# C's tokens pooled ahead of the projection, and B's keys with hi and lo stacked: one edit of a hybrid decoder layer

## The chip, the cores and the metric

One Trainium2 chip, all 8 cores, one launch. Every core runs the same program on its own 64 of the 512 tokens (keys and values of A and B are computed on every core). The metric is the device time of the slowest core, in microseconds.

## The reference

```python
h = rms_norm(x, norm_g); z = h @ w_in            # x: 512 x 1024, one layer
aq, ak, av, ag, bq, bkv, bbg, bg, cu, cg, mg = split(z)
# A: two softmax maps per head, w = p0 - lam * p1, out = w @ va, rms_norm, * silu(ag), @ w_branch[0]
# B: compressed (csc), selected and window attention, gated by sigmoid(bbg), * silu(bg), @ w_branch[1]
# C: trailing means of cu over windows 2, 4, 8, 16 (one per group of 128 channels), minus cu:
means[g] = (cs[t + 1] - cs[max(t + 1 - w, 0)]) / count
pooled = means - ug;  y = einsum('bsgc,gcd->bsgd', pooled, c_w) * c_scale;  yc = (y * silu(cg)) @ w_branch[2]
x = x + (g0 * ya + g1 * yb + g2 * yc) @ w_out    # g = sigmoid(mg)
```

## The kernel before

All work is a list of steps, SCHEDULE, written out by hand. Each of PE, ACT, DVE and POOL walks the same list in order and does its own part of a step, and semaphores order the engines; so a step that waits holds up what is behind it on its engine alone. A second list, STREAM, is the order in which SP loads the weights, 1 MB an item, into a ring of 7 slots and later 2 more. SP goes in order too: an item is loaded once the item that held its slot is used (L456 to L476).

The steps, in rough order. `x k` and `split sw k` make hi and lo parts of the input (times norm_g) and of B's key and value weights; `kv sw k` multiplies them, three matmuls a product (12 a step, L1094 on). `own bq.0` and such are the core's own 64 tokens times a weight item (`own_piece`): L1031 for aq, bq, ag, bg, cg, L1036 for ph, L1087 for the mg's. `bbg`, `osum` and `sums` are small matmuls, `consts` DVE's constants, `ssq`/`ssum` the sums of squares. `kd`, `ks`, `kn`, `ktr`, `ktd` copy, norm and transpose keys: ACT squares, DVE reduces (L827), POOL takes the power (L502, L503), DVE multiplies (L834), PE transposes, ACT and DVE write hi and lo. `qs`, `qn`, `qtr`, `qtd` are the same for queries. `cmp` and `ph`, `xb`, `phi2`, `kctr`, `csc`, `cps`, `cpt` are the compressed branch. `sc u`, `mx u`, `ps u`, `pt u`, `ptd u` are scores, maximum and exp, scale, transpose and its drain for 12 units: 0 to 3 are A's, 4 to 7 B's selected (S), 8 to 11 B's window (W). B's eight share one bank of PSUM, so `sc` waits for the exp before it. The causal mask is a fourth matmul on PE (L1210). `pv` are B's value products. `wx` (L1255) multiplies A's weights with x; `av` (L1050) brings it through the value weights; `wb`, `merge`, `mtr`, `wo` are the branch and output projections. All transposes of `TR_KINDS` share one bank (`tr_bank`), freed in the order of the list.

Around the change:
- C: `own cu.0/1` (L1040) multiply 80 of the core's tokens (16 of halo) by cu's 512 columns, 8 f32 matmuls of 512. ACT drains them to U with the norm factor (L680); `pool` (L1263) multiplies U with a band matrix that takes mean minus token, ACT drains it to pT, and `cw` (L1269) applies c_w. cu is late in the list, between csc and pool.
- B's scores: `three` (L1095 to L1097) adds Q_hi K_hi, Q_hi K_lo and Q_lo K_hi. Queries of the two groups lie in two halves of the partitions, zeros elsewhere; a unit is one head of each group.
- X (compressed blocks, written by DVE and POOL in `xb`) is read by `ph`. xn, the input for `wx`, is loaded by ACT's queue in step `xn`, into the bytes of hT.

## Time and profile before

| | us |
|---|---|
| runs of the kernel before, median of 3 | 202.55 (202.19 to 203.41) |
| the profiled execution, device time | 202.77 |
| its span, slowest core (6 of 0 to 7) | 201.2 |
| PE busy in that span | 192.4 |

A span goes from a core's first to its last instruction; the device time also holds 1.57 us around it. An f32 matmul shows as two records in the trace, an fp32r or bf16 one as one. The chain's durations are the steps from one matmul to the next; a matmul's own record is longer, as matmuls overlap.

### The profile page before, as it was taken

The numbers are of one execution on the slowest core, as the hardware profiler recorded it, in microseconds if no ns is written. First come the engines' busy times: TensorE is split into PE (matmuls) and PEld (weight loads), VectorE is DVE, ScalarE is ACT, GpSimd is POOL, SyncE is SP. The second block draws the span as 40 slices with busy tenths as digits, with TensorE's granted clock in tenths as the row PEclk, the third lists the DMA queues.
The fourth block names the chain that finished last, engine by engine and source line by source line (L and its number), as shares of the span: only waits on it lengthen the run. The fifth ranks groups of instructions, "written<-read, shape, count | busy, mean of one in ns | idle before, by whom it ended". The sixth has DMA issues, their size and how long they took to land.

```text
span 201.2 us, 3595 instructions; the slowest of 8 cores (199.7 to 201.2 us)
## 1 busy us (share of the span) xinstructions
PE 192.4 (96%) x1154; PEld 129.5 (64%) x1154; DVE 81.3 (40%) x169; ACT 68.7 (34%) x145; POOL 32.5 (16%) x53
## 2 busy tenths in 40 slices
...
DMA packets 8258, 53.51 MB, mean 266 GB/s; under 512 B 944, under 2 KB 1200, under 8 KB 2224
## 3 DMA queue, kind: packets, MB, share of 16 engines
...
q8 instruction: 10, 0.16, 0.3%
...
## 4 chain that ended last, share of the span: by engine, by line
PE 80%; DMA 11%; SPq 2%; issue 2%; ACT 1%; DVE 1%; POOL 0%; DVEq 0%; ACTq 0%; POOLq 0%
PE PS L1087 11%; DMA ring<-wst 11%; PE PS L1031 8%; PE PS L1095 8%; PE PS L1097 8%; PE PS L1096 8%; PE PS L1255 7%; PE PS L1103 4%; PE PS L1063 4%; PE PS L1036 4%; PE PS L1040 3%; PE PS L1225 2%; PE PS L1238 2%; PE PS L1050 2%; PE PS L1070 2%; PE PS L1081 2%
## 5 line engine op out<-in xcount | busy, mean ns | idle before, releaser
L1031 PE MATMUL PS<-ring,ho 128*64 128x256 f32 x160 | 19.0, 384 | 2.3 <-DMA ring<-wst 1.8
L1087 PE MATMUL PS<-ring,ho 128*64 128x512 f32 x88 | 21.0, 601 | 0.0
L1095 PE MATMUL PS<-kv_hi,hT_hi 128*128 128x512 f32 x48 | 20.5, 426 | 0.0
L502 POOL TENSOR_SCALAR st<-st 128x4 f32<-128x4 f32 (+3 forms) x12 | 3.2, 267 | 105.9 <-DVE st L827 63.1
L1096 PE MATMUL PS<-kv_lo,hT_hi 128*128 128x512 f32 x48 | 19.6, 409 | 0.0
L1097 PE MATMUL PS<-kv_hi,hT_lo 128*128 128x512 f32 x48 | 19.6, 409 | 0.0
L690 ACT ACTIVATE Pr<-PS,st 128x512 f32<-128x512 f32 x12 | 8.2, 688 | 29.3 <-DVE st L911 19.9
L1031 PEld LDWEIGHTS PS<-ring,ho 128*64 128x64 f32 x160 | 11.4, 136 | 9.2 <-issue 5.1
L503 POOL TENSOR_TENSOR st<-st,half_pow 128x4 f32<-128x4 f32 (+3 forms) x12 | 14.0, 1168 | 1.8
L1255 PE MATMUL PS<-WT,xn_sb 128*128 128x256 f32 x64 | 14.1, 381 | 0.0
L1255 PEld LDWEIGHTS PS<-WT,xn_sb 128*128 128x128 f32 x64 | 12.1, 190 | 2.4 <-issue 0.8
L911 DVE TENSOR_REDUCE st<-PS 128x1 f32<-128x512 f32 x12 | 8.3, 689 | 12.7 <-PE PS L1210 12.3
L759 DVE TENSOR_TENSOR kv_lo<-ring,kv_hi 128x512 fp32r<-128x512 f32 x12 | 8.1, 690 | 11.2 <-ACT kv_hi L583 11.1
L1087 PEld LDWEIGHTS PS<-ring,ho 128*64 128x64 f32 x88 | 5.6, 136 | 8.7 <-issue 8.3
L1097 PEld LDWEIGHTS PS<-kv_hi,hT_lo 128*128 128x128 f32 x48 | 9.4, 196 | 2.3
L1095 PEld LDWEIGHTS PS<-kv_hi,hT_hi 128*128 128x128 f32 x48 | 9.5, 198 | 2.0
L1096 PEld LDWEIGHTS PS<-kv_lo,hT_hi 128*128 128x128 f32 x48 | 9.3, 194 | 2.1
L765 DVE SCALAR_TENSOR_TENSOR hT_lo<-head,hT_hi 128x512 fp32r<-128x512 f32 x8 | 6.0, 750 | 10.8 <-ACT hT_hi L573 10.8
L624 ACT ACTIVATE PHT<-PS,head 128x256 f32<-128x256 f32 x8 | 3.8, 474 | 14.7 <-PE PS L1255 14.7
L827 DVE TENSOR_REDUCE st<-sqk 128x4 f32<-128x256 f32 (+1 forms) x10 | 5.2, 523 | 8.8 <-ACT sqk L616 8.7
L573 ACT ACTIVATE hT_hi<-head 128x512 fp32r<-128x512 f32 x8 | 5.8, 719 | 7.7 <-DMA head<-xs_a 3.6
L926 DVE TENSOR_REDUCE st<-sqk 128x2 f32<-128x256 f32 x1 | 0.4, 420 | 19.7 <-ACT sqk L636 19.7
...
## 6 DMA issues: line engine op xcount, KB each, us to landing
ring<-wst SPq DMA_DIRECT2D x39, 1024.0 KB, 13.9
more<-wst SPq DMA_DIRECT2D x4, 1024.0 KB, 13.4
head<-xs_b SPq DMA_DIRECT2D x2, 1024.0 KB, 13.3
xn_sb<-xn ACTq DMA_DIRECT2D x2, 1024.0 KB, 15.2
...
```

What stands on the lines that cost most here:

```text
L503: return pool.tensor_tensor(dst, dst, half_pow[0:dst.shape[0], :].broadcast_to(list(dst.shape)), ALU.pow)
L690: act.activation(Pr[:, n % 2, :], map_bank(a), ACT.Exp, bias=negmax[:, n % 2:n % 2 + 1], accum_out=rowsum[:, n % 2:n % 2 + 1]).then_inc(ex ...
L759: return dve.tensor_tensor(dst, src, hi.bitcast(F32), ALU.subtract)
L911: dve.tensor_reduce(negmax[:, n % 2:n % 2 + 1], map_bank(a), AX.X, ALU.max, negate=True).then_inc(maxed, 1)
L1031: ins = pe.matmul(bank[rows_(m), 0:HB], ho[:, k, HALO:QH], w[:, o:o + HB], start=k == 0, stop=k == NK - 1)
L1036: ins = pe.matmul(bank[rows_(m), 0:HID], X[:, l, m, :], w[:, o:o + HID], start=l == 0, stop=l == LP - 1)
L1063: ins = pe.matmul(half_bank(c, i)[rows_(n), :], oT[int(c[2])][:, k, :], wk[:, o:o + HB], start=k == 0, stop=k == 3)
L1087: ins = pe.matmul(bank[rows_(n), :], ho[:, k, HALO:QH], w[:, o:o + BW], start=k == 0, stop=k == NK - 1)
L1095: pe.matmul(o, s[0], m[0], start=start, stop=False)
L1096: pe.matmul(o, s[0], m[1], start=False, stop=False)
L1097: return pe.matmul(o, s[1], m[0], start=False, stop=stop)
L1255: ins = pe.matmul(wx_bank(a), xn[:, t, a * P:(a + 1) * P], WT[:, t, :, :].rearrange("p h q -> p (h q)"), start=t == 0, stop=t == NT - 1)
```

## The change

hr, the own tokens with the norm factor of each token (`odiag`, `orow`: a matmul that spreads the factors over the partitions, and a DVE product), is pooled by POOL in four `hpool` steps: the window of 2w is the sum of two windows of w, then times 1/count (inv, loaded by ACT's queue), then minus the token. The result hp (in X's bytes, until `cu.1` is done) is what cu's weights are multiplied with: each group of 128 columns with its own pooled tokens. U is then already pooled, and `ctr` transposes it for cw; `pool` goes. B's keys lie as one tile KB with hi in one half of the partitions and lo in the other; queries stand twice, and a unit is two heads of one group; so `both` takes two matmuls where `three` took three. kctr's KC likewise. The bbg columns and pv's columns follow the units. Both lists are new.

```diff
-STREAM = """sw.0 sw.1 bq.0 bq.1 ag.0 ag.1 aq.0 cmp.0 aq.1 bg.0 bg.1 ak.0 cg.0 cg.1 ak.1 mg0.0 mg0.1 mg0.2 ph.0 mg0.3 ph.1 ph.2 ph.3 mg1.0
-    mg1.1 mg1.2 mg1.3 cu.0 cu.1 mg2.0 mg2.1 mg2.2 mg2.3 av.0 av.1 wb2.0 wb2.1 wb1.0 wb0.0 wb1.1 wb0.1 wo.0 wo.1 wo.2 wo.3""".split()
+STREAM = """sw.0 sw.1 bq.0 bq.1 aq.0 ag.0 cmp.0 aq.1 ag.1 bg.0 bg.1 cg.0 ak.0 cg.1 cu.0 mg0.0 cu.1 mg0.1 mg0.2 mg0.3 ph.0 ak.1 ph.1 ph.2
+    ph.3 mg1.0 mg1.1 mg1.2 mg1.3 mg2.0 mg2.1 mg2.2 mg2.3 av.0 av.1 wb2.0 wb2.1 wb1.0 wb0.0 wb1.1 wb0.1 wo.0 wo.1 wo.2 wo.3""".split()
...
-    x 0, split sw 0, x 1, split sw 1, x 2, split sw 2, kv sw 0, split sw 3, x 3, x 4, kv sw 1, split sw 4, split sw 5, x 5, x 6, kv sw 2,
-    split sw 6, x 7, ssq 0, kv sw 3, split sw 7, kv sw 4, ssum 0, kv sw 5, ownh, own bq.0, own bq.1, ssum 1, ssq 1, osum, bbg, consts, sums,
-    kv sw 6, qs bq, drain bbg, kv sw 7, kd sw 0, ks sw 0, own ag.0, qn bq, kd sw 1, ks sw 1, kn sw 0, kd sw 2, kd sw 3, qtr bq, ks sw 2,
-    qtd bq, own ag.1, split cmp 0, own aq.0, kn sw 1, ks sw 3, ktr sw 0, kn sw 2, own aq.1, own bg.0, kn sw 3, drain ag, ktd sw 0, ktr sw 1,
-    rdiag, split cmp 1, cmp 0, split cmp 2, split cmp 3, ktd sw 1, qs aq, sc 4, rrow, qn aq, gates, mx 4, split ak 0, own bg.1, qtr aq, ps 4,
-    cmp 1, cmp 2, split ak 1, cmp 3, sc 5, own cg.0, pt 4, gate ag, drain bg, kv ak 0, split ak 2, sc 6, qtd aq, cmpd 0, cmpd 1, gate bg,
-    own cg.1, own mg0.0, mx 5, ps 5, pt 5, split ak 3, kv ak 1, ptd 4, mx 6, split ak 4, sc 7, ptd 5, ps 6, xb 0, pt 6, drain cg, own mg0.1,
-    ptd 6, gtr bg, mx 7, split ak 5, gate cg, kv ak 2, xb 1, sc 8, kv ak 3, own mg0.2, ps 7, mx 8, split ak 6, own ph.0, pt 7, own mg0.3,
-    sc 9, kv ak 4, sc 10, split ak 7, ps 8, mx 9, drain mg0, ptd 7, ps 9, pt 8, mx 10, pv 0, own ph.1, sc 11, ps 10, kv ak 5, pt 9, own ph.2,
-    ptd 8, mx 11, pt 10, ptd 9, own ph.3, ps 11, pt 11, ptd 10, drain ph, kv ak 6, ptd 11, kv ak 7, kd ak 0, ks ak 0, kd ak 1, own mg1.0,
-    kd ak 2, htr, drain pv0, own mg1.1, ks ak 1, late, phi2, kd ak 3, pv 1, own mg1.2, kn ak 0, kctr, own mg1.3, ktr ak 0, kn ak 1, drain mg1,
-    ks ak 2, ktr ak 1, ktd ak 0, xn, csc, kn ak 2, ktd ak 1, own cu.0, ktr ak 2, ks ak 3, cps, own cu.1, kn ak 3, drain pv1, ktd ak 2,
-    ktr ak 3, drain cu, cpt, ktd ak 3, pool, drain pool, pv 2, gtr cg, drain pv2, cw, sc 0, mx 0, sc 1, mx 1, drain cw, sc 2, own mg2.0, ps 0,
-    own mg2.1, pt 0, mx 2, ps 1, ptd 0, sc 3, pt 1, ps 2, mx 3, pt 2, own mg2.2, ps 3, ptd 1, pt 3, ptd 2, own mg2.3, ptd 3, wx 0, wxd 0,
-    wx 1, wxd 1, wx 2, wxd 2, wx 3, drain mg2, wx 4, wx 5, wxd 3, wx 6, wxd 4, wx 7, wxd 5, wxd 6, wxd 7, own av.0, own av.1, oas, oan,
-    own wb2.0, own wb2.1, otr, otd, merge 2, own wb1.0, own wb0.0, merge1 0, merge0 0, own wb1.1, mtr 0, merge1 1, own wb0.1, merge0 1,
-    own wo.0, mtr 1, own wo.1, own wo.2, final 0, own wo.3, final 1
+    x 0, split sw 0, x 1, split sw 1, x 2, split sw 2, split sw 3, split sw 4, kv sw 0, x 3, split sw 5, kv sw 1, x 4, x 5, x 6, kv sw 2,
+    split sw 6, kv sw 3, kv sw 4, kv sw 5, x 7, ssq 0, ownh, kv sw 6, consts, ssum 0, own bq.0, ssum 1, osum, ssq 1, bbg, split sw 7, sums,
+    own bq.1, qs bq, kv sw 7, kd sw 0, odiag, rdiag, kd sw 1, ks sw 0, kd sw 2, qn bq, ks sw 1, orow, own aq.0, drain bbg, ks sw 2, kn sw 0,
+    qtr bq, own ag.0, own aq.1, split cmp 0, kn sw 1, kd sw 3, ks sw 3, qtd bq, split cmp 1, ktr sw 0, gates, qs aq, cmp 0, own ag.1, kn sw 2,
+    kn sw 3, ktd sw 0, ktr sw 1, split cmp 2, split cmp 3, ktd sw 1, cmp 1, cmp 2, qn aq, drain ag, rrow, sc 4, hpool 0, own bg.0, own bg.1,
+    qtr aq, hpool 1, gate ag, sc 5, hpool 2, mx 4, cmp 3, split ak 0, drain bg, own cg.0, ps 4, own cg.1, hpool 3, kv ak 0, mx 5, cmpd 0,
+    cmpd 1, qtd aq, sc 6, split ak 1, pt 4, own cu.0, mx 6, ps 5, kv ak 1, split ak 2, sc 7, split ak 3, own mg0.0, own cu.1, pt 5, ps 6,
+    drain cg, ptd 4, ptd 5, kv ak 2, kv ak 3, gate bg, xb 0, sc 8, mx 7, ps 7, gtr bg, own mg0.1, pt 6, xb 1, own mg0.2, mx 8, ptd 6, pt 7,
+    ps 8, own mg0.3, sc 9, drain cu, ptd 7, own ph.0, drain mg0, pt 8, split ak 4, mx 9, pv 0, ps 9, sc 10, mx 10, kv ak 4, sc 11, split ak 5,
+    split ak 6, own ph.1, pt 9, ps 10, own ph.2, split ak 7, pt 10, gate cg, own ph.3, ptd 8, ptd 9, drain ph, ptd 10, kv ak 5, kv ak 6,
+    kv ak 7, mx 11, kd ak 0, kd ak 1, htr, own mg1.0, drain pv0, ps 11, kd ak 2, ks ak 0, pt 11, ptd 11, late, ks ak 1, own mg1.1, kn ak 0,
+    kn ak 1, kd ak 3, phi2, own mg1.2, ks ak 2, pv 1, ks ak 3, kctr, csc, drain pv1, ktr ak 0, ktr ak 1, kn ak 2, gtr cg, cps, kn ak 3,
+    ktd ak 0, own mg1.3, ktd ak 1, ktr ak 2, ktd ak 2, drain mg1, cpt, ktr ak 3, pv 2, ktd ak 3, drain pv2, ctr, xn, sc 0, sc 1, mx 0, sc 2,
+    sc 3, mx 1, ps 0, own mg2.0, pt 0, cw, own mg2.1, ps 1, mx 2, ps 2, pt 1, pt 2, ptd 0, own mg2.2, own mg2.3, drain cw, ptd 1, ptd 2, mx 3,
+    ps 3, pt 3, ptd 3, wx 0, wx 1, wx 2, wx 3, wxd 0, wx 4, wx 5, wxd 1, wxd 2, wx 6, drain mg2, wxd 3, wxd 4, wxd 5, wxd 6, wx 7, wxd 7,
+    own av.0, own av.1, oas, own wb2.0, oan, own wb2.1, otr, merge 2, otd, own wb1.0, merge1 0, own wb0.0, own wb1.1, merge0 0, mtr 0,
+    own wb0.1, merge1 1, own wo.0, merge0 1, mtr 1, own wo.1, own wo.2, final 0, final 1, own wo.3
...
+        hp = sb("hp", [P, 4, NK, Q], F32, early)
...
+        def rows_of(n):
+            return slice(n * DK, (n + 1) * DK)
+        def keys_of(n, g, t):
+            return KB[rows_of(n), :, g, 2 * t * P:2 * (t + 1) * P].rearrange("p b (t s) -> p t b s", t=2)
+        def queries_of(q, n, g):
+            return q[rows_of(n), AH + 2 * g:AH + 2 * g + 2, :]
...
-                    elif c in ("av", "wb1"):
+                    elif c in ("av", "cu", "wb1"):
...
+                elif kind == "hpool":
+                    hs = [sqo[:, :, :], xoh[:, :, :]]
+                    if a == 0:
+                        pool.wait_ge(hr_done, 1)
+                        pool.wait_ge(inv_in, 16)
+                        pool.wait_ge(ssum_done, 2)
+                        pool.wait_ge(lo_done, unit("sw", 3) + 1)
+                    w, was = WINDOWS[a], hr if a == 0 else hs[(a - 1) % 2]
+                    now = hs[a % 2]
+                    link(pool.tensor_tensor(now[:, :, w - 1:QH], was[:, :, w - 1:QH], was[:, :, w // 2 - 1:QH - w // 2], ALU.add))
+                    link(pool.tensor_tensor(hp[:, a, :, :], now[:, :, HALO:QH], inv[:, a, :].unsqueeze(1).broadcast_to([P, NK, Q]), ALU.mult))
+                    pool.tensor_tensor(hp[:, a, :, :], hp[:, a, :, :], hr[:, :, HALO:QH], ALU.subtract).then_inc(hp_done, 1)
+                    pool.wait_ge(hp_done, a + 1)
...
+                        wait_own(pool, "cu.1")
...
+                    act.dma_start(inv[:, :, :].rearrange("p g t -> p (g t)"), late_in[:, 4 * P:4 * P + 4 * Q]).then_inc(inv_in, 16)
...
+                        for g in range(G):
+                            ins = act.activation(keys_of(g, g, t), tr_bank[rows_of(g), :].rearrange("p (t b s) -> p t b s", t=2, b=2), ACT.Copy)
+                        ins.then_inc(tr_hi, 1)
...
-                        act.activation(U[:, :], own_bank(a)[0:QH, :], ACT.Copy, scale=r80[0:QH, :]).then_inc(u_done, 1)
-                    elif a == "pool":
-                        wait_made(act, a)
-                        act.activation(pT[:, :, :].rearrange("p g t -> p (g t)"), own_bank(a)[:, 0:4 * Q], ACT.Copy).then_inc(pT_done, 1)
+                        act.activation(U[:, :], own_bank(a)[:, 0:HB], ACT.Copy).then_inc(u_done, 1)
...
+                elif kind == "ctr":
+                    wait_tr_made(act, step)
+                    free_tr(act.activation(four(pT[:, :, :]), halves(tr_bank), ACT.Copy))
...
+                elif kind == "odiag":
+                    dve.wait_ge(ro_done, 1)
+                    dve.tensor_scalar(d80[0:QH, :], ident[0:QH, 0:QH], r80[0:QH, :], None, ALU.mult).then_inc(odiag_done, 1)
+                elif kind == "orow":
+                    wait_tr_made(dve, step)
+                    dve.wait_ge(ho_done, 1)
+                    ins = dve.tensor_tensor(hr[:, :, :], ho[:, :, :], tr_bank[:, 0:QH].unsqueeze(1).broadcast_to([P, NK, QH]), ALU.mult)
+                    free_tr(ins)
+                    wait_tr_drained(dve, step)
+                    dve.sem_inc(hr_done, 1)
...
+                            ins = low(keys_of(1 - g, g, t), tr_bank[rows_of(g), :].rearrange("p (t b s) -> p t b s", t=2, b=2), keys_of(g, g, t))
...
+                        wait_own(dve, "cu.1")
...
-                    for k in range(4 * i, 4 * i + 4):
-                        o = (k % 4) * BW
-                        ins = pe.matmul(bank[0:QH, :], ho[:, k, :], w[:, o:o + BW], start=k == 0, stop=k == NK - 1)
+                    wait_loaded(pe, "cu.0")
+                    wait_loaded(pe, "cu.1")
+                    pe.wait_ge(hp_done, 4)
+                    for k in range(NK):
+                        wk = slot_view(slot_of(f"cu.{k // 4}"))
+                        for m in range(2):
+                            g = 2 * m + i
+                            o = (k % 4) * BW + g * P
+                            ins = pe.matmul(bank[rows_(m), i * P:(i + 1) * P], hp[:, g, k, :], wk[:, o:o + P], start=k == 0, stop=k == NK - 1)
...
+            def both(o, u, k, stop):
+                pe.matmul(o, Q_hi[:, u, :], k, start=True, stop=False)
+                return pe.matmul(o, Q_lo[:, u, :], k, start=False, stop=stop)
...
-                    k = [v[:, uk, :] for v in ((KA_hi, KA_lo) if u == "A" else (KB_hi, KB_lo))]
-                    three(map_bank(a), (Q_hi[:, uq, :], Q_lo[:, uq, :]), k, True, False)
+                    if u == "A":
+                        three(map_bank(a), (Q_hi[:, uq, :], Q_lo[:, uq, :]), (KA_hi[:, uk, :], KA_lo[:, uk, :]), True, False)
+                    else:
+                        both(map_bank(a), uq, KB[:, uk, (uq - AH) // 2, :], False)
...
-                        three(o, (Q_hi[:, AH + u, :], Q_lo[:, AH + u, :]), (KC_hi[:, :], KC_lo[:, :]), True, False)
+                        both(o, AH + u, KC[:, u // 2, :], False)
...
-                elif kind == "pool":
-                    bank = small_bank("pool")
+                elif kind == "orow":
+                    pe.wait_ge(odiag_done, 1)
+                    wait_tr_free(pe, step)
+                    pe.matmul(tr_bank[:, 0:QH], ones[0:QH, :], d80[0:QH, :], start=True, stop=True).then_inc(tr_made, 1)
+                elif kind == "ctr":
                     pe.wait_ge(u_done, 1)
-                    pe.wait_ge(late_done, 16)
-                    for g in range(4):
-                        ins = pe.matmul(bank[:, g * Q:(g + 1) * Q], U[:, g * P:(g + 1) * P], band[0:QH, g * Q:(g + 1) * Q], start=True, stop=True)
-                    ins.then_inc(small_made, 1)
+                    wait_tr_drained(pe, ("pt", W0 + HPG - 1))
+                    transposes(step, blocks(U, 2))
                 elif kind == "cw":
                     bank = small_bank("cw")
-                    pe.wait_ge(pT_done, 1)
+                    wait_tr_drained(pe, ("ctr", 0))
```

## Rows read from the trace of the kernel before

**Rows 1.** The page's head: span, and PE's busy time, share and instructions.
```profile
span 201.2 us, 3595 instructions; the slowest of 8 cores (199.7 to 201.2 us)
...
PE 192.4 (96%) x1154; PEld 129.5 (64%) x1154; DVE 81.3 (40%) x169; ACT 68.7 (34%) x145; POOL 32.5 (16%) x53
```

**Rows 2.** All cores: span and mean granted clock, two of eight.
```profile
core 0: 200.6 us, clock 1.000
...
core 6: 201.2 us, clock 0.991
```

**Rows 3.** The chain that ended last: start, us, what; ten of its pieces.
```profile
34.76 0.43 PE PS L1095
...
40.61 1.95 PE PS L1031 x16
...
67.17 0.23 PE PS L1210
...
120.82 1.87 PE PS L1087 x8
...
134.25 3.49 PE PS L1040 x8
...
138.18 3.45 PE PS L1040 x8
...
142.64 1.08 PE PS L1263 x8
...
144.30 0.37 PE PS L1103 x2
...
160.90 14.01 PE PS L1255 x64
174.91 3.67 PE PS L1050 x64
```

**Rows 4.** The same chain, window 118 to 148 us: csc, U, cw, first sc.
```profile
132.85 0.11 PE PS L1096
...
142.40 0.24 issue
...
144.67 0.97 PE PS L1269 x8
145.64 0.29 PE PS L1095
```

**Rows 5.** PE's timeline, 24 to 34 us: start, us, line, operation, [idle before].
```profile
25.89 1.95 PE L1031 MATMUL PS<-ring,ho 128*64 128x256 f32 x16 [1.38 <-DMA ring<-wst]
28.26 1.95 PE L1031 MATMUL PS<-ring,ho 128*64 128x256 f32 x16 [0.43 <-DMA ring<-wst]
```

**Rows 6.** POOL's timeline, 22 to 29 us, with DVE at work beside it.
```profile
22.32 1.26 POOL L510 TENSOR_TENSOR ho<-misc_sb,head 128x640 f32<-128x640 f32 x1 [16.23 <-DMA misc_sb<-misc]
...
27.05 0.32 POOL L515 TENSOR_TENSOR sso<-sqo 128x64 f32<-128x64 f32 x1
27.33 1.30 POOL L516 TENSOR_TENSOR sso<-sqo 128x64 f32<-128x64 f32 x1
```

**Rows 7.** Busy time of PE, PEld, DVE, ACT, POOL in 121 to 145 us.
```profile
121.00:145.00 24.00, 23.52 (x130) 12.08 (x127) 10.38 (x24) 10.19 (x28) 8.92 (x11) 1.00 0.96 306
```

**Rows 8.** Groups by shape: busy us, mean ns of one.
```profile
L503 POOL TENSOR_TENSOR st<-st,half_pow 128x8 f32<-128x8 f32 x4 | 6.6, 1643 | 0.6
...
L834 DVE TENSOR_TENSOR kn<-kn,st 128x512 f32<-128x512 f32 x4 | 2.8, 689 | 1.6 <-POOL st L503 1.3 <-DVE T L963 0.3
...
L438 POOL TENSOR_TENSOR X<-T,head 128x496 f32<-128x496 f32 x2 | 2.6, 1298 | 15.5 <-ACT T L725 15.5
...
L708 ACT ACTIVATE T<-PS 32x128 f32<-32x128 f32 x4 | 1.1, 269 | 0.0
```

**Rows 9.** DMA issues at 30.4 and at 133.5 us: KB, us to landing.
```profile
ring<-wst SPq DMA_DIRECT2D x1, 1024.0 KB, 10.5
...
xn_sb<-xn ACTq DMA_DIRECT2D x1, 1024.0 KB, 18.3
```

More of the change, by code:

```diff
@@ L92, in hybrid_trunk @@
         c = {"own": lambda: chunk_of(s[1]), "pv": lambda: f"pv{s[1]}"}.get(s[0], lambda: s[0])()
-        if s[0] in ("own", "bbg", "pv", "pool", "cw") and c not in chunks:
+        if s[0] in ("own", "bbg", "pv", "cw") and c not in chunks:
             chunks.append(c)
-    SMALL = [c for c in chunks if c in ("bbg", "pool", "cw") or c[:2] == "pv"]
+    SMALL = [c for c in chunks if c in ("bbg", "cw") or c[:2] == "pv"]
     TANHS = [s[1] for s in steps if s[0] == "drain" and s[1] in ("ag", "bg", "cg", "ph")]
```

97 lines of the change are left out of this document (51 added, 46 removed).

## The prediction

> **What bounds the kernel now.** I read the page's head first: PE is busy 192.4 of 201.2 us [rows 1]. Next the cores: they lie close together, and the slowest had a granted clock of 0.991 where others had 1.000 [rows 2]. The reader is to see that no core stands out, so one core's chain can stand for all. Then the chain that ended last [rows 3, 4]. From 28 us on it is PE's own matmuls nearly without a break. The reader is to see each piece start where the last ended, and the few breaks: 1.38 and 0.43 us for bq's weights [rows 5], and one wait on ACT's U (142.40, 0.24 us of it "issue") [rows 4]. So time is gained by taking matmuls off PE, as long as no chain through ACT, DVE and POOL takes PE's place. In 121 to 145 us, where cu stood, PE is busy 23.5 of 24 us, and DVE 10.4, ACT 10.2, POOL 8.9 [rows 7]. That work stays almost whole while PE's shrinks by a third. This is where I look for what is late next.
>
> **What leaves PE.**
> - cu: two pieces of 3.49 and 3.45 us, 6.94 in all [rows 3]. The new form is 32 matmuls of 64 tokens by 128 columns, two side by side, over 8 k: exactly av's form, which takes 3.67 us (64 records, two a matmul) [rows 3]. Saves 3.27.
> - S and W scores: 8 units lose one 512-wide matmul of 0.233 us each (a slot of that width is 0.23) [rows 3]. Saves 1.87. The mask stays.
> - csc: 4 units lose one of 0.11 [rows 4]: 0.45.
> - pool, 1.08, goes [rows 3]; ctr, two transposes, comes at 0.37 (gtr's row) [rows 3]: 0.71. The drain of U stood bare between cu and pool; with U ready long before, its wait of about 0.5 goes.
> - orow is new: one small f32 matmul, two records. A record of pool's was 1.08/8 [rows 3], so 0.27; it lies in a wait (below). Bounds: 0 to 0.6.
> - pv only reorders columns: nothing. The memset of fewer Q columns on POOL lies before 28 us, where DMA is awaited.
>
> Sum 6.8 us. A gain at the start comes beside it.
>
> **The start.** Before, the third own piece starts at 40.61 [rows 3]. After: kv sw 5 ends near 24.5, and kv sw 6 (12 x 0.233 = 2.8) now fills the wait for bq. In ACT's queue x 3 now stands behind split sw 4, which waits for the first xs_b's data, so kv sw 3 begins some 0.8 late and kv sw 6 ends near 28.1. bq.0 (1.95, rows 5) ends 30.0; osum and bbg about 1.5, sums 1.0, bq.1 1.95: 34.4. Then qn bq is awaited: a square, a reduce, a power and a product with their hops, some 3.1. aq.0 starts at 37.5, 3.1 us earlier. kv sw 7 and orow are hidden there. Part of this is a half clock: from 34 to 37 us slots were 0.43 instead of 0.23 [rows 3], 1.2 GHz instead of 2.4, after PE had waited for bq and run very small matmuls; that is 1.6 us, on cores such as this one [rows 2]. Bounds 1.5 to 4. aq.1 is now wanted at 41.5; its load is the first that waits for the freed slot: issued 30.4, landed 10.5 later, 40.9 [rows 9]. I allow 0.3, at worst 1.5.
>
> **hpool and cu on their new place.** POOL runs 12 operations (4 adds of 520 to 632 columns, 8 others of 512) once qs aq's power is done, near 47.6. The nearest rows are 1.26 us for 640 columns and 1.30 for 496 in a spread pattern [rows 6, 8]. I take the dearer rate, 2.6 ns a column: 16.9 us, and 0.15 between two. Beside DVE the same 64 columns took 1.30 instead of 0.32 [rows 6], 0.98 more. With half the operations met by DVE that is 6 us, and since most meetings are partial I take 4: POOL ends near 70.3 (bounds 64 and 78). PE comes to cu.0, by its order and the durations above, near 72.2 (from aq.0: four more own pieces before cmp 3, cmp in 4 x 2.8, rrow, three sc, cg, kv ak 0). cu.1's weights wait for bg.0's slot (59) and land near 70. So both are just in time. Queued behind hpool on POOL are only xb's two halves, which also wait for cu.1, since hp lies in X's bytes; PE wants X only at ph.0, some 16 us after cu.1, against 2.6 us of work. DVE's xb 0 waits for cu.1 as well, and behind it in its queue stands mx 7, whose score unit must be free for sc 8, 6 us later. It fits. hr, the inv transfer (128 KB on ACT's queue, taken out of late), the doubled drains of ktr sw and the four of qtr bq cost ACT and DVE about 3 us in 38 to 50 us, where PE has kv work before it: nothing.
>
> Row and rule on this: the row just named shows POOL's operation slowed fourfold while DVE ran. The Trainium skill, "SBUF — State Buffer", section "SBUF: two separate sides", says that GpSimd and a Vector operation with two SBUF inputs hold one port pair by turns, and that the one that comes second is blocked for the other's whole length. The trace of before agrees in that one stretch. The rule speaks against putting twelve POOL operations beside DVE's splits and products: by it every meeting costs in full, and the fourth rival below is its result, 204.1; with partial meetings it is the 198.0 of the sum.
>
> **The stage from kv ak 7 to sc 0.** Call kv ak 7's end K (before 120.82) [rows 3]. sc 0 started at 145.64 [rows 4], 24.8 later. PE's work in it after: 24.82 - 6.94 (cu) - 0.45 - 0.71 - 0.5 - 0.97 (cw, moved behind sc 3) [rows 4] + 0.59 (pt 11, moved in) = 15.8 us. The chain of the other engines: POOL's power for a k tile is 1.64 and 0.27 before it, four of them [rows 8]. ks ak 1 ends K+5.2. phi2's power stands next in POOL's queue and needs PE's phi2, behind two mg1 pieces and pt 11: K+6.0; ACT, POOL, DVE: K+8.5. Only then DVE reduces tiles 2 and 3, and POOL ends them at K+11.4 and K+13.7. Meanwhile PE transposes kctr at K+9.8 and, with nothing between, waits about 1.1 for its two drains before csc. DVE does csc, kn 2, cps and then kn 3 (0.69, rows 8), until K+16.2; ktr ak 3 on PE ends K+17.0. ACT has gtr cg's four, ktd 0 to 2, drain mg1, and then cpt's four of 0.27 [rows 8], until K+18.15; pv 2 waits for them: K+18.4 to 19.0. ctr, ACT's ktd 3 and DVE's low of it: sc 0 at K+19.85. So PE waits 4.0 us here: what stood bare before (U) is replaced by cpt's drain and kn 3. Bounds: 0 and 6.
>
> **sc 0 to wx 0.** Before 160.90 - 145.64 = 15.26 [rows 3, 4]. After: cw's 0.97 more, and pt 3 is now the last work before wx 0, where mg2.3 stood between. ptd 3 (0.42 and two hops) is bare: about 1.0. Sum 17.25. xn is issued after ctr, at sc 0's start; it landed 18.3 us after issue with the weights' queue full beside it [rows 9]. The weights are further ahead by then, as cu's slots are freed some 60 us earlier and PE waits in K's stage while they land, so I take 10 to 14: hidden.
>
> **The sum.** aq.0 at 37.5. From there to K before: 120.82 - 40.61 = 80.2; + 3.67 (cu moved in) - 1.87 - 0.59 (pt 11) + 0.3 = 81.7: K = 119.2. sc 0 at 139.05, wx 0 at 156.3. From wx 0 on nothing changes: 201.2 - 160.9 = 40.3. Span 196.6. The profiled execution took 202.77 with span 201.2, 1.57 around it: 198.2, which is 4.6 less than 202.77. That execution is 0.2 over the median of 202.55, so I predict 198.0.
>
> **The rivals.**
> - PE stays the bound in K's stage: for it, its share of 96%; against it, the chain just followed. The 4.0 go: 194.0. Chance 0.22.
> - xn lands late: as before, 18.3 after sc 0's start, 1.1 after wx 0 could begin: 199.1. For it, its later issue; against, an emptier queue. Chance 0.12.
> - The transfers are the bound, so that less PE work brings nothing: for it, DMA's share of 0.96 in 121 to 145 us [rows 7]; against, PE's waits on weights are 1.81 us in all [rows 5], and cu moved forward lets ak.1 and what follows load sooner. 202.5. Chance 0.09.
> - hpool is late, the side on which it is slower: if DVE meets every operation, 16.9 + 12 x (0.15 + 0.98) = 30.5 us from 47.6, 78.1, and cu.0 starts 6.1 after its turn: 204.1. It costs from POOL's end at 72.2 on, and eats the whole gain from 76.8. For it, rows 6; against, DVE is busy about half of that time. Chance 0.14 for a delay over 2 us, 0.06 for 6.5 or more, the doubled drains taken with it.
> - The forecast: 0.43.
>
> A measurement of this kernel tells about 1% from no change, 200.5 to 204.6. Faster by over 1%: 0.43 + 0.22 + 0.12 and a little of the hpool case: 0.78. Within 1%: 0.16. Slower: 0.06. Eight in ten: from 194.5 (PE the bound, a little kept) to 202.5 (no gain).
>
> **What would show it.** cu's line at 3.7 us near 72 to 76 us; eight 0.233 slots fewer; aq.0 near 37.5; POOL's twelve operations ending before cu.0; PE idle before csc, pv 2 and sc 0, some 4 us together, and about 1 before wx 0; no wait on xn. I am wrong if cu.0's wait names POOL, if K's stage shows no PE idle, or if PE waits on weights after 45 us.

## The result and the profile after

The changed kernel took 203.74 us (median of 16 runs) and the kernel before, run beside it, 202.65 (16 runs): a ratio of 1.0047, 95% interval 1.0031 to 1.0064. It is slower by half a per cent where 198.0 us, 2.2% less, was predicted, and it lies outside the range of 194.5 to 202.5. Single cores were granted a clock of 0.81 for a long stretch in some executions of several kernels, the two of this case among them; that is why cores are compared below at equal mean clock, and why some medians stand far above their cores' spans.

The page's head of the changed kernel, then three of its cores. PE's busy time fell by 2.8 us from [rows 1], and no core has the 1.000 that core 0 had in [rows 2]. The two belong together, as a matmul at a lower clock is busy for longer: between two cores at full clock, core 7 of before (190.9) and core 3 of e13_bank (185.2, the changed kernel's work in a slightly other order), it fell by 5.7. Of the predicted 6.8, 0.5 was a wait, and orow's two records take 0.3 back, so the matmuls left PE about as predicted. What did not follow is the span.

```profile
span 202.3 us, 3712 instructions; the slowest of 8 cores (199.5 to 202.3 us)
...
PE 189.6 (94%) x1186; PEld 128.7 (64%) x1186; DVE 88.7 (44%) x174; ACT 70.0 (35%) x148; POOL 48.3 (24%) x65
```

```profile
core 1: 199.5 us, clock 0.989
...
core 4: 202.3 us, clock 0.981
...
core 7: 202.3 us, clock 0.983
```

The chain that ended last on core 4, the pieces that answer to [rows 3, 4]: start, us, what.

```profile
34.17 3.53 PE PS L1084 x16
...
76.04 1.90 PE PS L1100 x32
...
83.48 1.75 PE PS L1100 x32
...
124.36 1.87 PE PS L1147 x8
...
143.35 0.76 PE PS L1155
144.11 0.43 PE PS L1156
...
161.85 14.05 PE PS L1322 x64
175.90 3.67 PE PS L1110 x64
```

cu is L1100: 1.90 and 1.75 us, 3.65 for the 6.94 of before. What the reader is to see first is the 3.53 us of bq.1: the same sixteen products took 1.95 in [rows 5]. They run at 1.2 GHz: the granted clock is 0.76 and 0.82 in the two windows from 32 to 40 us, and such a stretch at half the clock is called a dip below. The scores of sc 0 at 143.35 do too: 0.43 a slot, where 0.23 is full speed.

PE's timeline of the changed kernel around the third own piece: start, us, line, operation, [idle before].

```profile
33.14 1.02 PE L1195 MATMUL PS<-ones,rall 128*128 128x2 f32 x8 [0.76 <-DVEq L845]
34.10 3.60 PE L1084 MATMUL PS<-ring,ho 128*64 128x256 f32 x16
40.53 0.34 PE L1328 MATMUL PS<-d,ones 80*128 80x80 f32 x2
41.67 1.95 PE L1084 MATMUL PS<-ring,ho 128*64 128x256 f32 x16 [0.80 <-DVEq L894]
```

The same view behind K, and ahead of wx 0. These are the waits that the prediction listed (kctr's drains, kn 3, cpt's drain, sc 0, ptd 3), with one ahead of cpt besides.

```profile
134.49 0.25 PE L1161 MATMUL PS<-KC,Q_hi 128*128 128x32 f32 x1 [0.78 <-DVE KC L797]
140.00 0.30 PE L1168 MATMUL PS<-ident,T 128*128 128x128 f32 x1 [0.70 <-DVEq L1025]
140.74 0.63 PE L1250 MATMUL PS<-ident,kn 128*128 128x128 f32 x4 [0.44 <-DVE kn L882]
141.70 0.65 PE L1310 MATMUL PS<-T 128*64 128x256 f32 x4 [0.33 <-ACT T L747]
143.35 0.76 PE L1155 MATMUL PS<-KA_hi,Q_hi 128*128 128x512 f32 x1 [0.62 <-ACT pT L732]
161.85 1.32 PE L1322 MATMUL PS<-WT,xn_sb 128*128 128x256 f32 x5 [0.79 <-DVE WT L926]
```

POOL's first and last operation on the pooled tokens; PE wants them at 76.04. Beside DVE the twelve cost 1.2 to 1.7 us each, where the row of [rows 6] with 640 columns has 1.26.

```profile
51.65 1.24 POOL L569 TENSOR_TENSOR sqo<-hr 128x632 f32<-128x632 f32 x1 [0.39 <-POOL st L520]
...
68.11 1.27 POOL L571 TENSOR_TENSOR hp<-hp,hr 128x512 f32<-128x512 f32 x1
```

Most of a meeting is paid by DVE instead. POOL's operations at 57.80 and 59.23 us, DVE's two gate products beside them, and the same two products in the kernel before, core 6, with POOL's new work absent:

```profile
57.80 1.30 POOL L570 TENSOR_TENSOR hp<-misc_sb,inv 128x512 f32<-128x512 f32 x1
59.23 1.27 POOL L571 TENSOR_TENSOR hp<-hp,hr 128x512 f32<-128x512 f32 x1
```

```profile
58.20 1.17 DVE L936 SCALAR_TENSOR_TENSOR zag<-th,zag 128x256 f32<-128x256 f32 x1 [0.27 <-DVE zqa L896]
59.48 1.31 DVE L939 TENSOR_TENSOR zag<-zag,subln 128x256 f32<-128x256 f32 x1
```

```profile
62.42 0.42 DVE L882 SCALAR_TENSOR_TENSOR zag<-th,zag 128x256 f32<-128x256 f32 x1
62.95 0.42 DVE L885 TENSOR_TENSOR zag<-zag,subln 128x256 f32<-128x256 f32 x1
```

Each of DVE's two starts second and ends 0.3 us behind POOL's: 1.17 and 1.31 us for 0.42. That agrees with what the prediction cites from the Trainium skill, the blocking for the other's whole length, but on DVE's side. DVE's splits that read one input from PSUM, KB at 51.30 and 55.20, kept their 0.69 us each beside POOL.

The starts of four steps and the span, in us; K is the end of kv ak 7. "Full" is a core whose mean clock is 1.000 in the profile: core 7 of before, and core 2 of e10_fillK, which has the changed kernel's order to the last step (only waits are filled).

| | before, core 6 | predicted | after, core 4 | before, full | after's order, full |
|---|---|---|---|---|---|
| third own piece | 40.61 | 37.5 | 41.67 | 39.11 | 39.52 |
| K | 120.8 | 119.2 | 124.0 | 119.2 | 121.9 |
| sc 0 | 145.64 | 139.05 | 143.35 | 143.95 | 141.19 |
| wx 0 | 160.90 | 156.3 | 161.85 | 159.31 | 158.15 |
| span | 201.2 | 196.6 | 202.3 | 199.7 | 198.6 |

So the span missed by 5.7 us, of which 2.0 is there at full clock (198.6 against 196.6), and 2.0 are there at the third own piece already (39.52 against 37.5). The other 3.7 come with the clock: 2.15 up to the third piece (41.67 - 39.52) and 1.54 between sc 0 and wx 0 (18.50 - 16.96). Core 7, at 202.3 us too, has no dip at sc 0, but one of double length at the start.

### The profile page after: what moved, and what is told of

Its sections match the earlier page's. It is cut to its first block, busy times and chain, and to the rows that moved or that the text cites. A ratio compares the mean times of both kernels' runs of the same rounds, so it can differ in the third digit from the quotient of the medians.

```text
span 202.3 us, 3712 instructions; the slowest of 8 cores (199.5 to 202.3 us)
## 1 busy us (share of the span) xinstructions
PE 189.6 (94%) x1186; PEld 128.7 (64%) x1186; DVE 88.7 (44%) x174; ACT 70.0 (35%) x148; POOL 48.3 (24%) x65
## 4 chain that ended last, share of the span: by engine, by line
PE 73%; DVE 8%; DMA 6%; issue 4%; ACT 4%; SPq 1%; POOL 0%; DVEq 0%; ACTq 0%; POOLq 0%
PE PS L1147 11%; PE PS L1322 7%; PE PS L1155 7%; PE PS L1157 6%; PE PS L1156 6%; PE PS L1084 6%; DMA head<-xs_b 6%; PE PS L1168 4%; PE PS L1089 4%; PE PS L1123 4%; PE PS L1292 2%; PE PS L1110 2%; PE PS L1100 2%; PE PS L1130 2%; PE PS L1305 2%
## 5 line engine op out<-in xcount | busy, mean ns | idle before, releaser
L519 POOL TENSOR_SCALAR st<-st 128x4 f32<-128x4 f32 (+3 forms) x12 | 4.4, 368 | 86.5 <-DVE st L980 42.5
L1084 PE MATMUL PS<-ring,ho 128*64 128x256 f32 x160 | 20.5, 408 | 0.8 <-DVEq L894 0.8
L1155 PE MATMUL PS<-kv_hi,hT_hi 128*128 128x512 f32 x48 | 19.7, 410 | 0.0
L1157 PE MATMUL PS<-kv_hi,hT_lo 128*128 128x512 f32 x48 | 19.0, 395 | 0.0
L1156 PE MATMUL PS<-kv_lo,hT_hi 128*128 128x512 f32 x48 | 19.0, 395 | 0.0
L726 ACT ACTIVATE Pr<-PS,st 128x512 f32<-128x512 f32 x12 | 8.3, 688 | 27.9 <-DVE st L965 22.7
L797 DVE TENSOR_TENSOR kv_lo<-ring,kv_hi 128x512 fp32r<-128x512 f32 x12 | 9.2, 783 | 7.9 <-ACT kv_hi L615 7.8
L1155 PEld LDWEIGHTS PS<-kv_hi,hT_hi 128*128 128x128 f32 x48 | 9.0, 188 | 3.5 <-issue 1.6
L1089 PE MATMUL PS<-ring,X 128*64 128x256 f32 x64 | 7.8, 385 | 0.0
```

Of the source, the lines that this page charges most:

```text
L726: act.activation(Pr[:, n % 2, :], map_bank(a), ACT.Exp, bias=negmax[:, n % 2:n % 2 + 1], accum_out=rowsum[:, n % 2:n % 2 + 1]).then_inc(ex ...
L797: return dve.tensor_tensor(dst, src, hi.bitcast(F32), ALU.subtract)
L1084: ins = pe.matmul(bank[rows_(m), 0:HB], ho[:, k, HALO:QH], w[:, o:o + HB], start=k == 0, stop=k == NK - 1)
L1089: ins = pe.matmul(bank[rows_(m), 0:HID], X[:, l, m, :], w[:, o:o + HID], start=l == 0, stop=l == LP - 1)
L1155: pe.matmul(o, s[0], m[0], start=start, stop=False)
L1156: pe.matmul(o, s[0], m[1], start=False, stop=False)
```

## The experiments

All times of cores are means over all executions of a kernel at that clock. "Full" is 0.996 or more, "0.99" 0.985 to 0.995, "0.98" 0.978 to 0.984, and a half-clock dip of some 3.4 us lowers the mean by about 0.0085. The experiments ran on several chips. The kernel before ran beside each: full 199.7 on three of them (136 cores) and 199.6 on the one of e13 to e16 (53), 0.99 200.8. The changed kernel: no core full, 0.99 200.0 (52 cores), 0.98 201.6 (64). So at equal clock, 0.99, the changed kernel is 0.8 us faster.

**e1_keys: the stacked keys alone, in the old order.**

```
kernel before + KB, KC, keys_of, queries_of, both(...), columns of pv and bbg; SCHEDULE, STREAM, cu, pool as before
```

> The kernel before with one part alone: B's and the pooled keys with stacked halves, scores of two products instead of three, and the gate's and pv's columns that go with them; cu, pool and the order stay as before. If the parts are sound and the order lost them, this gains what the prediction took off PE for it: 8 x 0.233 + 0.45 = 2.3 us, of which 0.5 may stay behind K, so 200.2 to 200.9 us against 202.6 (ratio 0.988 to 0.992). If the chip gives nothing back for less work on PE here (a transfer or another engine sets the pace), the ratio is 0.998 or more.

Median 225.54, most executions with a pair of cores at 0.81; full cores 200.3 us (23 of them). The sum was wrong here: 2.3 us less on PE, and the core isn't faster but 0.6 slower. PE's timeline of core 1, and the copies' groups in 38 to 56 us, of this kernel and then of core 0 of before:

```profile
46.12 0.63 PE L1129 MATMUL PS<-ident,kn 128*128 128x128 f32 x4 [1.72 <-DVE kn L855]
...
54.76 0.47 PE L1122 MATMUL PS<-KB,Q_hi 128*128 128x512 f32 x1 [0.81 <-DVE KB L776]
```

```profile
L776 DVE TENSOR_TENSOR KB<-PS,KB 64x512 fp32r<-64x512 f32 x4 | 2.8, 689 | 0.1
...
L776 DVE TENSOR_TENSOR Q_lo<-PS,Q_hi 64x256 fp32r<-64x256 f32 x4 | 1.7, 423 | 1.8 <-ACT Q_hi L670 1.7
```

```profile
L759 DVE TENSOR_TENSOR KB_lo<-PS,KB_hi 128x512 fp32r<-128x512 f32 x2 | 1.4, 686 | 0.0
...
L759 DVE TENSOR_TENSOR Q_lo<-PS,Q_hi 64x256 fp32r<-64x256 f32 x2 | 0.8, 422 | 1.0 <-ACT Q_hi L653 1.0
```

64 x 512 takes 689 ns and 128 x 512 takes 686: a copy cut in two by partitions costs twice. DVE gets 1.4 + 0.9 us more, ScalarE as much, and this stretch is on their chain. The Trainium skill, "VectorE: DVE Perf Modes", section "The TRN2 errata", counts a fixed part and the elements of the free dimension, by which 64 and 128 partitions cost the same. The trace agrees.

**e9_keysfill: the same with own aq.1 in the longer wait.**

```
- ks sw 3, ktr sw 0, kn sw 2, own aq.1, own bg.0
+ ks sw 3, own aq.1, ktr sw 0, kn sw 2, own bg.0
```

> The first try (the kernel before with the stacked keys alone) with one step moved: own aq.1 ahead of ktr sw 0, where PE waited 1.72 us for DVE's kn because the queries' and keys' halves now take twice as many instructions on DVE and ScalarE. On cores at full clock the first try had the same milestones as the kernel before (K at 119.9 us in both, the end 0.6 later): if that wait and the one of 0.81 ahead of sc 4 ate the 2.3 us, a core at full clock now spans 198.5 to 199 instead of 199.6, and far fewer than 26 of 64 cores fall to the low clock of 0.81 from about 50 us on. If the small parts' instructions on DVE are what paces the stretch, the wait moves to the next transposes and the span stays at 200.

204.35 us, ratio 1.0088 (1.0060 to 1.0116), full cores 200.3: the second theory. The wait went to the next transposes: on core 1 PE waits 1.92 us for KB at 50.85. No core of 32 fell to 0.81, in e1_keys, on another chip, 26 of 64 did.

**e15_nokeys: the changed kernel without the stacked keys.**

```
changed kernel, its SCHEDULE and STREAM, with three products per score and the keys' halves as before
```

> The changed kernel with the stacked keys taken back (three products per score, the old halves), the new order and cu's part kept. By PE's arithmetic it loses 8 x 0.233 + 0.45 = 2.3 us against the changed kernel: at equal clock 200.8 us of span at full clock. If the keys' halves cost DVE and ScalarE at the start what they save on PE (as in the old order), it loses 1 us or less: 198.5 to 199.5 at full clock.

Median 209.07; full cores 201.0 (6) against 198.5 (5) in e10_fillK: the keys are worth 2.5 us in the new order, the 2.3 of PE's arithmetic. The new order is what makes them pay. What is left of the change, cu on pooled tokens and the order, then costs 1.3 against before's 199.7, where the sum had 4.5 less on PE alone. Core 4 against core 7 of before, by the steps of the table: third piece +0.4, from there to K +3.75, K to sc 0 -4.7, sc 0 to wx 0 +1.6, tail +0.1.

**e2_start: the changed kernel with the old start.**

```
x 0 ... gates as in the kernel before, with odiag ahead of qn bq and orow behind kn sw 0; then cmp 1, cmp 2, hpool 0 ... as changed
STREAM up to cg.1 as in the kernel before
```

> The changed kernel with the start in the order of before, up to the fourth piece of own products (ag.0 ahead of aq.0, consts behind bbg, split sw 7 ahead of kv sw 4, own bq.0 and bq.1 together ahead of the sums); the two new small steps for the row factors are put into it. The rest is the changed kernel's order. If the new start lost the time (the third own piece came at 41.67 us, 1.06 later than before, behind half a clock), it comes at about 40.9 us, the dip of the clock at 34 to 38 us shrinks, and the time falls by 0.5 to 1 us at least, and to 3 us if the later dips go with it. If the losses are those behind K, the ratio to before stays at 1.003 to 1.006 (203.3 to 203.9 us).

Median 229.5 with cores at 0.81 in all executions; full cores 203.7 (17), 5.2 more than 198.5. Both theories fall: with the new parts in it (orow, the stacked keys), the old start is 5 us slower than the new one. The order of the new start isn't where the changed kernel loses. On core 5 PE waits 0.91, 1.14 (for hr), 1.72 (kn) and 0.81 (KB) between 39 and 58 us, and K is at 127.3.

**e5_bq1, e6_consts, e7_both: three edits of the start.**

```
e5:  - bbg, split sw 7, sums, own bq.1, qs bq        + bbg, split sw 7, own bq.1, sums, qs bq
e6:  - kv sw 6, consts, ssum 0 ... split sw 7, sums  + kv sw 6, ssum 0 ... split sw 7, consts, sums
e7:  - kv sw 6, consts, ssum 0, own bq.0, ssum 1, osum, ssq 1, bbg, split sw 7, sums, own bq.1
     + kv sw 6, ssum 0, own bq.0, ssum 1, osum, ssq 1, own bq.1, bbg, split sw 7, consts, sums
```

> The changed kernel with bq's second piece (16 products, 1.9 us at full clock) between bbg and the sums, where it stands behind the sums before. It fills the 1.0 us in which PE waits for DVE there, and stands between small products that leave PE little to do. If that wait and the thin stretch behind it bring the half clock of 33 to 38 us (on seven or eight cores in the changed kernel, some 1.7 us each), the dip goes on most cores, the fourth piece of own products comes 2 to 2.7 us earlier, and the time falls by 1.5 to 2.5 us (201.2 to 202.2). If the dip has to do with the stretch's own load, only the wait is saved: 0.5 to 1.0 us.

> The changed kernel with DVE's constants (4.65 us beside POOL's work on the own tokens, 2.45 us in the kernel before) behind the two halves of the sum of squares and split sw 7, as before. If they hold back the sums (DVE's rall ends at 32.1 instead of 30.0), the wait ahead of the sums (0.76 to 1.0 us) goes and the fourth piece of own products comes 1 us earlier; the time falls by about 1 us. If they only move, and delay the row factors by as much as they let the sums through earlier, the wait reappears ahead of aq.0 and the time stays within 0.4 us of 203.7.

> The changed kernel with both: bq.1 ahead of bbg, and DVE's constants behind split sw 7. Theory of the start (order of the start costs 4.2 us against the forecast): 2 to 3.5 us less than the changed kernel, 200.2 to 201.7. If the start isn't what sets the end, 203 or more.

e5_bq1: median 208.33, one undisturbed execution, 202.67 us; full cores 198.1 (7). On core 3 bq.1 ends 2.5 us earlier than at full clock before the edit, the third piece comes at 38.93, and its wait has grown to 1.65 us. Five of eight cores have no dip at 32 to 44 us in the profile. e6_consts: median 209.91, undisturbed executions 1.0054 (1.0033 to 1.0074), full cores 199.3 (6): the constants behind the sums are worse, so their early place, which I took for the culprit after reading the profile, is right. e7_both: 1.0111 (1.0078 to 1.0143), full cores 198.8 (2); the third piece on core 5 at 39.8, 0.9 behind e5_bq1, with a wait of 2.50 us ahead of it.

**e11_fillstart: products that nobody reads in the two waits of the start.**

```
+ spin(tr_bank, 3) ahead of the sums' wait;  spin(PS[:, B_SC, :], 3) ahead of aq.0's
  def spin(o, n): n times pe.matmul(o, identb, mask[:, 0:o.shape[1]], start=True, stop=True)
```

> The changed kernel with such products in two waits of the start: three of 512 columns ahead of the sums and three ahead of aq.0 (0.7 us in 0.76 to 1.0 us of wait, twice). If idle PE brings the half clock of 32 to 40 us (seven of eight cores), it goes on most cores, and they gain 1.7 us each: 202 to 202.5 us. If it is the thin load of bbg's and the sums' small products, the dips stay, and the time with them (203.5 to 204).

Median 211.25, no full core, 0.98 202.3 us. The dips at 32 to 40 us stayed on seven of eight cores, and the sums came later. So idle PE isn't all of that dip. With bbg and bq.1 moved (e13_bank, e14_bankK) none of the eight profiled cores that weren't at 0.81 dips in 32 to 40 us: what seems to go with it is the run of small products (osum, bbg, sums) with nothing wide between. That is seen on few cores and isn't shown.

**e13_bank and e16_beforebank: bbg ahead of bq.0.** aq.0 shares a bank with bq, and bq's leaves only with qn bq. With bbg first, aq.0 gets bbg's.

```
e13: - own bq.0, ssum 1, osum, ssq 1, bbg, split sw 7, sums, own bq.1, qs bq, kv sw 7, kd sw 0
     + bbg, own bq.0, ssum 1, osum, ssq 1, split sw 7, own bq.1, sums, qs bq, drain bbg, kv sw 7, kd sw 0
e16: - kv sw 5, ownh, own bq.0, own bq.1, ssum 1, ssq 1, osum, bbg
     + kv sw 5, ownh, bbg, own bq.0, own bq.1, ssum 1, ssq 1, osum
```

> The changed kernel with bbg ahead of bq.0 and its drain ahead of the keys' steps, and bq.1 ahead of the sums: aq.0 then takes the bank that bbg left (its drain needs the row factor alone, about 34 us) instead of bq's, which waits for qn bq at 38 to 39. If the third own piece waits for that bank, it starts right behind orow, at 37 to 37.5 us, 2 us ahead of the changed kernel's cores at full clock, and cores at full clock span 196.5 to 197.5 us (198.5 in the changed kernel's order). If the queries' and keys' norms on DVE, ScalarE and POOL pace the whole stretch, aq.0 comes early but the wait reappears ahead of ktr sw 0 or sc 4, and the span at full clock is 198 or more.

> The kernel before with one step moved: bbg ahead of bq.0, in the wait for bq.0's weights (0.99 us). The third own piece (ag.0) then waits for bbg's bank and not for qn bq. If the bank holds it, its wait of 0.81 us goes, and bbg's 1.2 us lie in the wait for weights: 1 to 1.8 us less (ratio 0.991 to 0.995). If the norms pace the stretch, the wait reappears ahead of ktr sw 0 and the ratio is 0.998 or more.

PE's timeline of e13_bank, core 3, at full clock:

```profile
36.85 1.95 PE L1084 MATMUL PS<-ring,ho 128*64 128x256 f32 x16
40.06 0.41 PE L1168 MATMUL PS<-ident,zqb 128*128 128x128 f32 x2 [1.26 <-DVE hr L861]
40.53 3.67 PE L1084 MATMUL PS<-ring,ho 128*64 128x256 f32 x32
45.03 0.63 PE L1168 MATMUL PS<-ident,kn 128*128 128x128 f32 x4 [0.83 <-DVE Q_lo L797]
```

The third piece starts at 36.85 without a wait: it was the bank. But two waits, 2.1 us together, stand right behind, K comes at 121.1 (121.3 in e5_bq1), full cores 198.1 (6), as there; the median is 224.45 since 20 of 40 cores ran at 0.81 from 46 to 50 us on. The third piece is 2.1 us earlier than in e5_bq1 and K 0.2. So PE is not what paces 30 to 57 us; DVE, ScalarE and POOL are, with the sums, norms and splits of queries and keys. e16_beforebank: 0.9976 (0.9954 to 0.9997), full cores 199.4, in the gap between the two expectations: the bank's wait goes, 1.14 us of wait for the sums and 0.73 for kn stand in its place.

**e17_orow: the row product later.**

```
- ks sw 1, orow, own aq.0                    + ks sw 1, own aq.0
- cmp 0, own ag.1, kn sw 2, kn sw 3, ktd sw 0    + cmp 0, ktd sw 0, orow, own ag.1, kn sw 2, kn sw 3
```

> e13_bank with the row product orow (one small product, and DVE's 0.81 us on the transposes' bank) moved from ahead of aq.0 to behind the first quarter of the compressed keys, in front of ag.1; POOL's pooled tokens then start at 52 us and must end by 76. If orow's copy holds the queries' transposes up, the wait of 1.26 us there goes and K comes at 119.6 to 120.2 us on a core at full clock (121.1 in e13_bank), span 196.6 to 197.2. If the norms pace the stretch, the wait shows up ahead of ktr sw 0 and K stays at 120.8 to 121.2, span 198.

1.0418 (1.0375 to 1.0462), on a chip on which the kernel before took 205.15: a bad edit. The queries' wait fell to 0.25, but on core 1 the keys' rose:

```profile
46.57 0.63 PE L1168 MATMUL PS<-ident,kn 128*128 128x128 f32 x4 [2.08 <-DVE Q_lo L797]
...
56.68 1.09 PE L1168 MATMUL PS<-ident,kn 128*128 128x128 f32 x4 [4.25 <-DVE kn L886]
```

hr now stands ahead of kn 2 and kn 3 in DVE's queue and waits for a product of PE that stands behind cmp 0: 4.25 us. The first row is the norms' chain itself, without orow: 2.08. It agrees with e13_bank.

**e10_fillK: the waits behind K filled.**

```
+ spin ahead of csc (5 of 256 columns), cpt (2 of 512), ktr ak 3 (1), pv 2 (1), sc 0 (2)
```

> The changed kernel with products whose result nobody reads in five waits behind K: ahead of the compressed scores (5 of 256 columns), cpt (2 of 512), ktr ak 3 (1), pv 2 (1), sc 0 (2), together some 2 us in 2.9 us of waits; nothing of the computation is left out. If the clock falls at 140 to 148 us because PE stood idle there, no core dips in that stretch and the slowest core gains up to 1.7 us: 202.0 to 203.0 us; cores without a dip there stay as they were. If the clock has nothing to do with the waits, the time is 203.7 or, where a product ends behind the wait, up to 0.5 more.

In four of the five executions a pair of cores or two had a mean of 0.94 to 0.95 (median 209.21); the fifth took 203.09. Full cores 198.5 (5). Windows at 140 to 148 us: us, busy PE, PEld, DVE, ACT, POOL, then the clock; core 4 of the changed kernel and core 4 of this one:

```profile
140.00:144.00 4.00, 2.60 (x13) 1.54 (x14) 3.32 (x6) 2.50 (x7) 0.00 (x0) 0.91 0.99 344
144.00:148.00 4.00, 4.00 (x14) 2.37 (x13) 1.48 (x4) 0.84 (x3) 0.00 (x0) 0.66 0.99 320
```

```profile
140.00:144.00 4.00, 3.21 (x17) 1.42 (x17) 3.41 (x6) 3.00 (x8) 0.00 (x0) 1.00 0.90 324
144.00:148.00 4.00, 4.00 (x18) 2.36 (x20) 2.26 (x5) 1.56 (x4) 0.00 (x0) 1.00 1.04 336
```

No core of eight dips there; in the changed kernel 3 did, in e5, e6 and e7 with the same bare waits 7, 5 and 7, in e3 and e8 with part of them filled by real work 7 each. sc 0 comes no later. Against a rule "such waits always bring the dip" stand e15_nokeys (2 of 8 cores, 3.2 us of waits) and e13_bank (none of its 4 cores at full clock).

**e3_kfill, e8_kfill2, e12_mg2early: real work in the same waits.**

```
e3:  + ktr ak 0, ktr ak 1 ahead of csc; ctr ahead of cpt; own mg2.0 ahead of sc 0
e8:  as e3, but ctr behind sc 1
e12: e5_bq1 + own mg1.3 ahead of pv 1; own mg2.0 ahead of ktd ak 1, own mg2.1 behind cpt; ctr behind sc 1; cw behind pt 3
```

> The changed kernel with the stage behind K filled: the first two transposes of A's keys ahead of the compressed scores, the transpose of cu's rows ahead of cpt, and the first piece of mg2 ahead of sc 0. If the five waits there (2.9 us together) and the half clock that follows them at sc 0 cost the time, the waits fall to about 1.3 us, the clock stays at full through sc 0 on most cores, and the time falls by 1.6 to 3 us (200.7 to 202.1). If sc 0's start is set by the keys' chain on DVE and ACT, and PE catches up in it, the time stays within 0.5 us of 203.7.

> The changed kernel with the stage behind K filled, but with the transpose of cu's rows behind sc 1 (in the first try at this stage it stood bare ahead of cpt, and ScalarE's copy of it held the row products up by 1.5 us): the first transposes of A's keys ahead of the compressed scores, mg2.0 ahead of sc 0. If the waits there (2.9 us, 1.0 of it covered now at csc and 0.6 at sc 0) and the half clock that follows them on three of eight cores cost the time, 1 to 2.5 us less than 203.7; if the stage is bound by the chain of DVE and ScalarE through the keys' norms, no less than 203.3.

> The changed kernel with bq.1 ahead of the sums (which alone brought cores at full clock to 198.1 us of span) and real work in the stage behind K: mg1.3 ahead of pv 1, mg2.0 ahead of the last transposes of keys, mg2.1 behind cpt, cu's transpose behind sc 1, and cw behind the last transpose of probabilities. If the waits behind K and the clock's dip with them cost the time, the waits there fall from 2.9 to under 1 us, no dip at 140 to 148 us, and the time is 199.5 to 201; if the chain through DVE and ScalarE sets sc 0 whatever lies on PE, the waits come back between sc 0 and wx 0 and it is 202 or more.

e3_kfill 1.0148 (1.0115 to 1.0181), e8_kfill2 1.0082 (1.0053 to 1.0112): at full clock 198.2 (3 cores) and 197.9 (5), 0.3 and 0.6 less than the changed order, yet the dip at sc 0 on seven of eight cores. In e3 ctr's copy on ScalarE made cpt wait 1.47 us. e12_mg2early 1.0254 (1.0208 to 1.0301). Core 1:

```profile
143.55 0.47 PE L1155 MATMUL PS<-KA_hi,Q_hi 128*128 128x512 f32 x1 [1.26 <-DVE KA_lo L797]
152.59 1.08 PE L1292 MATMUL PS<-fold,Pr 128*128 128x64 f32 x8 [1.05 <-DVE Pr L975]
158.06 1.94 PE L1292 MATMUL PS<-fold,Pr 128*128 128x64 f32 x8 [2.53 <-DVE Pr L975]
```

3.4 us of work more before sc 0 (two pieces of mg2, less ctr), and still 2.8 us of waits: from K to sc 0 it took 22.3 us for 19.4. The softmax behind sc 0 has lost its cover, with 3.6 us of waits and a dip at 152 to 168 us on all eight cores. So hardly any of the added work was hidden, and mg2 can cover one of the two places. That in a fixed order it also holds up the transposes for which DVE and ScalarE wait would explain this, but isn't shown.

**e14_bankK, e18_orowK, e4_old_order: combinations.** e14 is e13 with e10's products, e18 is e17 with them.

```
e4: order of before; own cu.0, cu.1 ahead of mg0.0; pool, drain pool out; own mg2.0, mg2.1 where cu stood; cw behind pt 3
```

> The same with the products that fill waits behind K as in e10_fillK. Both effects together: 196.5 to 197.5 us of span at full clock, no dip at 140 to 148 us, and the slowest core at one dip at most: 199.5 to 201.5 us. If filling PE here draws the low clock of 0.81 on a pair of cores, as in four of five executions of e10_fillK, the median is 207 or more.

> e17_orow with the waits behind K filled as in e10_fillK: the same span at full clock within 0.3 us, no dip at 140 to 148 us. If no pair of cores falls to 0.81, its slowest core has one dip at most and the time is 198.5 to 200 us (ratio 0.98 to 0.987), the first version faster than the kernel before. If a pair falls, as in all four executions of e14_bankK, 222 us or more.

> All parts of the changed kernel (stacked keys, cu on pooled tokens) in the order of before: cu's two pieces ahead of mg0, pool gone, and in the place that cu's pieces left behind K the first two pieces of mg2; cw behind the last transpose of probabilities. If the parts are sound and the new order lost them, this keeps most of the 6.8 us taken off PE: 196 to 198.5 us. If the parts bring waits of their own whatever the order (POOL's sums beside DVE, cu waiting for them), it is 200 us or more.

e14_bankK: the ten cores that weren't at 0.81 were all full, at 198.1 us, with no dip anywhere before 196 us; but 22 of 32 were at 0.81, all four executions 223. e18_orowK: 1.0343 (1.0292 to 1.0394), with e17's 4.25 us. e4_old_order: 1.1463 (1.1398 to 1.1527). 30 of its 48 cores had a mean of 0.84 to 0.86, the rest 0.95 to 0.98 with spans of 212 to 216 us. Against 196 to 198.5 that is a plain miss; how much of it is waits and how much is clock can't be told without a full core, so it decides little. Of all ratios only that of e16_beforebank is below 1, by 0.2%.

## Why the prediction was wrong

- **cu, S and W scores, csc, ctr.** Right: 3.65 us for cu (3.67), two products and the mask per score; e15_nokeys gives the keys 2.5 us (2.3).
- **hpool.** Right that it would be in time, but its end was right by luck: it ran from 51.65 (47.6) to 69.4 (70.3), so it started 4 us late and took 17.7 us for 22.7, as the meetings, put at 4 us, hardly show on POOL; DVE has most of them. PE came to cu.0 at 76.04 (72.2) and didn't wait. The rival of 204.1 gives nearly the measured time by a delay that did not occur.
- **K to sc 0, sc 0 to wx 0.** Right at full clock: 19.3 (19.85) with 2.9 us of waits (4.0), and 16.96 (17.25) with 0.8 ahead of wx 0 (1.0). xn brought no wait, and PE waited for no weights after 45 us. That refutes the rivals of PE as the bound in K's stage, of xn, and of the transfers.
- **The start: the step that failed.** "aq.0 starts at 37.5, 3.1 us earlier" became 39.52 at full clock and 41.67 on the slowest core, 1.06 later than before. Three things in it were wrong. It ended bq.1 at 34.4, where at full clock it ended at 35.5, since the sums waited 0.73 us for DVE. From there the steps to qn bq, put at 3.1 us, took 4.05. And 1.6 of the 3.1 earlier was a half clock counted as gone; it is there on seven of eight cores (four of eight in the kernel before), on four of them for 6.8 us instead of 3.4, and now meets bq.1 itself. Worse, even a right 37.5 would have brought little: e13_bank has 36.85, and K is 0.2 us earlier than in e5_bq1, 0.8 earlier than in e10_fillK.
- **"From there to K": PE's arithmetic, 81.7.** 82.4 from 39.52, and 84.3 from 36.85 in e13_bank. The drains that I booked as "nothing", hidden by kv work, sit on the chain through DVE, ScalarE and POOL that paces the stretch up to sc 4 (in the old order, e1_keys, 1.72 and 0.81 us of wait). My sum ran PE alone from the first piece to K.
- **The clock: a term that was missing.** The sum went by full clock and ended on the slowest core, which is the one with the most dips. At full clock the changed kernel's order, with e10_fillK's products in its waits, is 1.2 us faster (198.5 against 199.7); at 0.99 the changed kernel itself is 0.8 faster. Its slowest core has two dips, at the start and at sc 0, that of the kernel before one; a dip costs 1.1 to 1.6 us by the means above. That turns 1.2 us less into 1.1 more. For the dip at sc 0 e10_fillK shows that filled waits take it away; for the one at the start, that moving bbg and bq.1 does is seen on few cores, and filled waits alone did not. What else decides whether a core dips stays open.
